# Hybrid attention layer on eight cores: c as one row, shift rows one a step, and work moved from GpSimd to VectorE

**Trace summary.** The page is one execution under the profiler, slowest core; times in us unless marked ns, Lnnn a source line. Parts: engine busy times, 40 slices in busy tenths (PEclk is TensorE's granted clock), DMA queues, the critical chain, the costliest instruction groups (busy, mean ns, idle before and its releaser), DMA issues.

```text
span 236.3 us, 3211 instructions; the slowest of 8 cores (230.8 to 236.5 us)
## 1 busy us (share of the span) xinstructions
PE 212.0 (90%) x1206; PEld 153.7 (65%) x1206; DVE 145.8 (62%) x261; ACT 92.0 (39%) x182; POOL 87.2 (37%) x82
## 2 busy tenths in 40 slices
PE   8389999688999898599999998998999899997992
PEld 8368676356667896477456876887785456774751
DVE  2577855889366995929575627834433777994104
ACT  4243303555148873022243125444413474294100
POOL 0000000097006409956896947868990000000000
PEclk9859999997999999689999999999999999999999
DMA  6799759999942007891310009942311962081002
GB/s 165 221 367 318 264 132 275 335 285 361 289 149 63 3 0 172 297 289 53 119 50 1 0 7 207 320 139 89 119 60 31 291 258 89 3 305 50 0 0 89
DMA packets 9952, 37.00 MB, mean 157 GB/s; under 512 B 1233, under 2 KB 2001, under 8 KB 9042
## 3 DMA queue, kind: packets, MB, share of 16 engines
q1 hardware_dynamic: 9938, 36.82, 50.3%
HBM read 36.29 MB, written 0.52 MB: 156 GB/s over the span
## 4 chain that ended last, share of the span: by engine, by line
PE 62%; DVE 17%; DMA 11%; ACT 4%; issue 2%; SPq 1%; POOL 1%; DVEq 0%; ACTq 0%; POOLq 0%
PE ps L481 10%; PE ps L482 9%; PE ps L483 9%; PE ps L582 6%; PE ps L862 6%; PE ps L828 5%; DMA scale_raw<-in_ada 4%; DMA w_ga_c<-in_w_own 4%; DMA xt<-in_x_t 3%; DVE h_b L1259 3%; PE ps L500 2%; PE ps L818 2%; PE ps L617 2%; DVE stat L1336 2%; PE ps L786 1%
## 5 line engine op out<-in xcount | busy, mean ns | idle before, releaser
L1673 POOL TENSOR_TENSOR gate_row<-gate_row,gate_in 128x512 f32<-128x512 f32 x16 | 21.1, 1317 | 1.3
L481 PE MATMUL ps<-wv,h_a 128*128 128x512 f32 x32 | 15.1, 472 | 7.1 <-DVE wv L1252 4.4
L1670 POOL TENSOR_TENSOR gate_in<-gate_in,small 128x512 f32<-128x512 f32 x16 | 17.1, 1068 | 9.1 <-DMA gate_in<-in_w_gate 9.1
L1629 POOL TENSOR_TENSOR tab_kb<-cos_sin,par 128x512 f32<-128x512 f32 x1 | 1.3, 1292 | 47.2 <-ACT swapped L937 47.2
L918 ACT ACTIVATE wv<-w_raw 128x512 fp32r<-128x512 f32 x8 | 5.0, 629 | 24.6 <-DMA w_raw<-in_w_kv 24.6
L481 PEld LDWEIGHTS ps<-wv,h_a 128*128 128x128 f32 x32 | 6.5, 202 | 12.5 <-DVE h_a L1259 8.5
L481 PE MATMUL ps<-wk,h_b 128*128 128x512 f32 x32 | 14.2, 443 | 0.0
L481 PE MATMUL ps<-wv,h_b 128*128 128x512 f32 x32 | 13.7, 428 | 0.0
L482 PE MATMUL ps<-wv,h_a 128*128 128x512 f32 x32 | 13.6, 424 | 0.0
L1229 DVE SCALAR_TENSOR_TENSOR scale_raw<-scale_raw,silu_rows 128x1024 f32<-128x1024 f32 x8 | 10.2, 1278 | 5.3 <-DMA scale_raw<-in_ada 5.3
L483 PE MATMUL ps<-wv,h_a 128*128 128x512 f32 x32 | 13.5, 422 | 0.0
(11 more groups left out here) (247 smaller groups left out, 570.8 us busy)
## 6 DMA issues: line engine op xcount, KB each, us to landing
scale_raw<-in_ada SPq DMA_DIRECT2D x8, 512.0 KB, 9.8
shift_raw<-in_ada SPq DMA_DIRECT2D x8, 512.0 KB, 7.7
gate_in<-in_w_gate SPq DMA_DIRECT2D x16, 256.0 KB, 2.9
w_raw<-in_w_kv SPq DMA_DIRECT2D x7, 512.0 KB, 6.9
xt<-in_x_t SPq DMA_DIRECT2D x7, 512.0 KB, 8.4
w_qa<-in_w_own SPq DMA_DIRECT2D x1, 2048.0 KB, 10.4
w_qb<-in_w_own SPq DMA_DIRECT2D x1, 2048.0 KB, 17.6
w_o_a<-in_w_out SPq DMA_DIRECT2D x1, 2048.0 KB, 13.3
```

The costliest lines, as they stand in the source:

```text
L481: pe.matmul(o, h_of(slot, 0, k), w[:, k, 0, 0:n], start=(k == 0), stop=False)
L1670: pool.tensor_tensor(gate_in[:, n % 2, :], gate_in[:, n % 2, :], silu_c[:, n // 2:n // 2 + 1].broadcast_to([P, CW]), ALU.mult).then_inc(ga ...
L1673: pool.tensor_tensor(gate_row[:, half], gate_row[:, half], gate_in[:, n % 2, :], ALU.add).then_inc(gate_sum, 1)
```

**Timings so far.**

- time, median of 3 runs: 239.54 us (238.8 to 257.17)
- profiled execution: 238.35 us, span of its slowest core 236.5 us
- busy in the span: PE 212.0 us (90%), DVE 145.8 (62%), ACT 92.0 (39%), POOL 87.2 (37%)
- DMA: 37.00 MB, mean 157 GB/s

**Reference program.**

```python
def layer(x, c, cos, sin):                      # x (1, 1024, 1024), c (1, 1024), all f32
    shift, scale, gate = split(silu(c) @ w_ada + b_ada, 3)
    h = rmsnorm(x, norm_gain) * (1 + scale) + shift
    qa, ka, va, ga, qb, kb, vb, gb = split(h @ w_in)      # 512,128,128,512 | 512,512,512,512
    # A: 8 query heads of 64 on 2 key heads, window of +-128 tokens, a sink logit per head
    qa, ka = rope(rmsnorm(qa), cos, sin), rope(rmsnorm(ka), cos, sin)
    ya = windowed_softmax_with_sink(qa, ka) @ va
    # B: 4 heads, two softmaxes each over all tokens
    qb, kb = rope(rmsnorm(qb), cos, sin), rope(rmsnorm(kb), cos, sin)
    p = softmax(qb @ kb / 8)                               # [head, 2]
    yb = rmsnorm((p[0] - lam * p[1]) @ vb, subln) * 0.8
    y = concat(ya * silu(ga), yb * silu(gb)) @ w_out
    return x + gate * y
```

**Change tried.** c is loaded as one row; ScalarE takes its silu on one partition, TensorE multiplies it by a column of ones into PSUM (between 6 and 14 of the warm-up matmuls, 18 before), VectorE sums the first scale slice against PSUM, and ScalarE copies the rows to SBUF for the later ones. The shift rows are summed and multiplied one a step, k-1 in step k, and the loads of the second and third shift slices are issued one step earlier. The rotary tables, the lows of A's key weights and the gate sums go from GpSimd to VectorE, the gate sums as one operation a slice instead of two and spread over the A stage; the angles are computed in steps 1 to 4. The own row's 1/rms is multiplied and inverted ahead of A's keys and values, into bank 5. The A heads' pieces, two waits of B's first exponentials, and the turns and products of the output change places.

```diff
         ("V", 3, 4), ("A", 0, 6), ("K", 4, 5), ("K", 5, 4), ("QA", OWN, 2), ("Q", OWN, 6), ("K", 6, 7), ("K", 7, 3),
         ("V", 4, 5), ("V", 5, 4), ("V", 6, 5), ("V", 7, 4))
 IN_LOOP = PROJ[0:2] + PROJ[3:7] + PROJ[2:3]
-SHIFTS = ((), (), (0,), (1,), (2,), (3, 4), (5,), (6, 7))
-WARM_UPS = 18
+WARM_UPS = (6, 14)
 DONE = {(kind, s): n + 1 for n, (kind, s, _) in enumerate(PROJ)}
 BANK = {(kind, s): b for kind, s, b in PROJ}
 
...
                     sp.wait_ge(w_row, k - W_SLOTS + 1)
                 sp.dma_start(w_raw[:, k % W_SLOTS, :], w_kv[k]).then_inc(w_in[k % W_SLOTS], 16)
 
-            sp.dma_start(c_in[:, :], c_rows).then_inc(c_loaded, 16)
-            params_load(0, load)
+            sp.dma_start(c_in[0:1, :], c_row).then_inc(c_loaded, 16)
             scale_load(0)
             sp.dma_start(xt[:, 0, 0, :], x_t[0, 0, :, 0, :]).then_inc(x_first, 16)
+            params_load(0, load)
             sp.dma_start(w_raw[:, 0, CW:2 * CW], w_kv[0, :, CW:2 * CW]).then_inc(w_first, 16)
             sp.dma_start(w_raw[:, 0, 0:CW], w_kv[0, :, 0:CW]).then_inc(w_in[0], 16)
             scale_load(1)
...
             x_load(0, 1)
             for k in range(2, NK):
                 scale_load(k)
+                if k == 2:
+                    w_load(k)
+                    shift_load(0)
+                    shift_load(1)
+                    continue
                 w_load(k)
                 if k == 3:
                     x_load(0, 2)
...
                     x_load(0, 3)
                 elif k == 6:
                     sp.dma_start(cst[:, 0:LEAD], consts[:, 0:LEAD]).then_inc(lead_in, 16)
-                if k < 4:
-                    shift_load(k - 2)
-                elif k == 4:
-                    shift_load(2)
-                    shift_load(3)
-                else:
-                    shift_load(k - 1)
+                shift_load(k - 1)
             shift_load(NK - 1)
             sp.dma_start(wkva_raw[:, :, :], w_kva).then_inc(kva_in, 16)
...
-            for n in range(6):
+            for n in range(12):
                 gate_load(n)
             sp.wait_ge(proj_done, DONE["K", NT - 1])
             for place, first, end in w_ga_parts[0:2]:
                 sp.dma_start(place[:, :, :], w_own[2, :, first:end, :]).then_inc(ga_in, 16)
-            gate_load(6)
-            gate_load(7)
             sp.dma_start(w_o[0][:, :, :], w_out[:, 0:NK // 2, :]).then_inc(wo_in[0], 16)
-            for n in range(NK, 2 * NK):
+            for n in range(12, 2 * NK):
                 gate_load(n)
...
             pe.wait_ge(ones_set, 1)
-            for n in range(WARM_UPS):
-                pe.matmul(bank[0][:, 0:P], ones[:, :], ones[:, :], start=True, stop=True)
+            def warm_up(count):
+
+                for n in range(count):
+                    pe.matmul(bank[0][:, 0:P], ones[:, :], ones[:, :], start=True, stop=True)
+
+            warm_up(WARM_UPS[0])
+            for b in (6, 7):
+                take(b, silu_set, 1)
+            pe.wait_ge(silu_row, 1)
+            for n in range(2):
+                last = pe.matmul(bank[6 + n], ones[0:1, :], c_in[0:1, n * CW:(n + 1) * CW], start=True, stop=True)
+            last.then_inc(silu_mm, 1)
+            warm_up(WARM_UPS[1])
 
             for k in range(NK):
                 pe.wait_ge(h_lo[0], k + 1)
...
                             pe.wait_ge(row_first, 1)
-                        for j in SHIFTS[k]:
-                            shift_rows(j)
+                        shift_rows(k - 1)
                     last = three_products(bank[b], s, wk if kind == "K" else wv, k, kind == "V" and k == NK - 1)
...
 
-            project(7, {1: shift_row_spread, 2: shift_row_a, 5: close_first})
+            def last_shift_rows():
+                shift_rows(NK - 1)
+
+            def own_row():
+
+                take(5, own_set, 1)
+                pe.matmul(bank[5][:, OWN_STD:OWN_STD + P], row_of(OWN), std_first[:, :], start=True, stop=True
+                          ).then_inc(own_std, 1)
+
+            project(7, {1: last_shift_rows, 3: shift_row_spread, 4: shift_row_a, 6: close_first})
+            own_row()
             keys_values_a()
 
-            def own_row():
+            def second_squares():
 
                 take(3, v_row_kept, 1)
-                pe.matmul(bank[3][:, OWN_STD:OWN_STD + P], row_of(OWN), std_first[:, :], start=True, stop=True
-                          ).then_inc(own_std, 1)
-
-            def second_squares():
-
-                pe.wait_ge(own_set, 1)
                 for k in range(NK):
                     square_rows(1, k, 3, SSQ2)
 
...
-            project(9, {1: own_row, 5: second_squares})
-            project(10, {0: turns(0), 2: second_std, 4: turns(1)})
-            project(11, {0: turns(2), 3: closing(4, 5), 6: turns(3)})
-            project(12, {0: value_row, 2: turns(ROPE_KA), 6: turns(JOB["K", 4])})
-            project(13, {2: turns(JOB["K", 5]), 6: turns(ROPE_QA)})
-            project(14, {4: turns(ROPE_Q)})
-            project(15, {0: closing(6, 7), 1: first_scores_a, 7: first_turn_a})
-            project(16, {0: turns(JOB["K", 6]), 1: heads_a_1, 4: heads_a_2, 5: turns(JOB["K", 7]), 7: heads_a_3})
-            project(17, {2: heads_a_4, 4: heads_a_5, 7: heads_a_6})
-            project(18, {2: heads_a_7, 5: heads_a_8, 7: sum_gates})
-
...
+
+            project(9, {5: second_squares})
+            project(10, {0: turns(0), 2: second_std, 4: turns(1)})
+            project(11, {0: turns(2), 3: closing(4, 5), 6: turns(3)})
+            project(12, {0: value_row, 2: turns(ROPE_KA), 6: turns(JOB["K", 4])})
+            project(13, {2: turns(JOB["K", 5]), 6: turns(ROPE_QA)})
+            project(14, {4: turns(ROPE_Q)})
+            project(15, {0: closing(6, 7), 1: first_scores_a})
+            project(16, {0: first_turn_a, 1: turns(JOB["K", 6]), 3: heads_a_1, 5: turns(JOB["K", 7]), 6: heads_a_2})
+            project(17, {0: heads_a_3, 4: heads_a_4, 6: heads_a_5})
+            project(18, {2: heads_a_6, 3: sum_gates, 5: heads_a_7, 7: heads_a_8})
...
             turn_b(2)
             gate_b(4, 8)
             values_b(2)
+            turn_y(1, 0, 4, 3)
             turn_b(3)
-            turn_y(1, 0, 4, 3)
             project_out(1, 0, 4, 0)
             values_b(3)
-            for part in (1, 2):
-                project_out(1, 0, 4, part)
+            project_out(1, 0, 4, 1)
             turn_y(2, 4, 7, 7)
-            for part in range(len(OUT_PARTS)):
-                project_out(2, 4, 7, part)
+            project_out(1, 0, 4, 2)
+            project_out(2, 4, 7, 0)
+            project_out(2, 4, 7, 1)
             turn_y(3, 7, 8, 5)
+            project_out(2, 4, 7, 2)
             for part in range(len(OUT_PARTS)):
                 project_out(3, 7, 8, part)
 
         @block.scalar
         def _(act):
             act.wait_ge(c_loaded, 16)
-            act.activation(silu_rows[:, :], c_in[:, :], ACT.Silu).then_inc(silu_set, 1)
+            act.activation(c_in[0:1, :], c_in[0:1, :], ACT.Silu).then_inc(silu_row, 1)
             act.wait_ge(load, 16)
             act.activation(silu_c, param("c"), ACT.Silu).then_inc(setup_act, 1)
 
...
             high_x(0, 0)
             high_w(0, 1)
             high_w(0, 0)
+            act.wait_ge(scale_sum, 1)
+            act.activation(silu_rows[:, :], ps[3][:, :, :].rearrange("p a c -> p (a c)"), ACT.Copy).then_inc(silu_set, 1)
             for k in range(1, NK):
                 if k == 1:
                     high_x(0, k)
...
                 act.wait_ge(b_max, 2 * h + c + 1)
                 if h >= 2:
                     act.wait_ge(b_turn, h - 1)
-                if h == 0 and c == 0:
-                    act.wait_ge(proj_done, len(PROJ))
+                if h < 2 and c == 0:
+                    act.wait_ge(proj_done, DONE["V", NT - 2 + h])
                 act.activation(prob[:, h % 2, c, :], ps[c][:, :, :].rearrange("p a c -> p (a c)"), ACT.Exp,
                                bias=bst[:, 0, 2 * h + c:2 * h + c + 1],
                                accum_out=bst[:, 1, 2 * h + c:2 * h + c + 1]).then_inc(b_exp, 1)
...
             weights_a(6)
             weights_a(7)
             low_product_a(0)
+            high_v(6)
             high_pa(6)
-            high_v(6)
-            high_pa(7)
             copy_gate(0, 3)
             copy_gate(1, 0)
+            high_pa(7)
             high_v(7)
             weights_b(0, 0)
             weights_b(0, 1)
...
             copy_own_gate(gb_done, slice(CW, D), gb_kept)
             act.wait_ge(setup_act, 4)
             act.activation(spare, eps, ACT.Sqrt)
+            copy_y(1, 0, 4, 3)
             high_p(3)
-            copy_y(1, 0, 4, 3)
             for h in range(HB - 1):
                 square_y(h)
             root_y(0, 0, HB - 1)
...
-            dve.wait_ge(load, 16)
-            link(dve.tensor_scalar(param("b_scale"), param("b_scale"), 1.0, None, ALU.add))
-            link(dve.tensor_copy(pos_f, pos_i))
```

(171 more changed lines are left out.)

**Predicted.** Weight slots, freed only after late shift rows, were taken to bound the first steps, VectorE next; TensorE is nearly always busy from 100 us. Gains 5 + 1 + 5 + 0.5 = 11.5 us, 239.5 to 228 us, range 221 to 235.

**Effect.** Faster: a run takes 4.3% less time than it did.

| | before | changed |
|---|---|---|
| time, median | 239.17 us | 229.14 us |
| profiled execution | 238.35 us | 229.65 us |
| span of the slowest core | 236.5 us | 227.5 us |

The ratio of the times is 0.957, with a 95% interval of 0.950 to 0.964: 10 us faster.

What follows compares the result with a forecast made beforehand.

Steps and rivals of the forecast that it cites:

- The eight steps: Projection steps up to about 69 us: one shift row a step frees raw weight slots 5.8 us earlier; gain 5 us.
- The start: Kernel start: 512 KB of c no longer run ahead of the first scale slice; gain 1 us.
- The reciprocal of the own row's rms: Behind the loop: made before A's keys, it removes a 3.9 us wait and 3.2 us of lower clock; 5 kept.
- The lows beside GpSimd: Behind the loop: lows cost VectorE about 2.4 us, but h_b lows no longer run beside GpSimd's; nearly even.
- The gate sums: From 100 us on: they only have to keep up; sixteen operations of about 0.7 us fit into VectorE's idle time.
- The way to a slower end: Gate sums waiting in VectorE's order hold up lows and maxima until 180 us, ending at 246 us; slower 0.04.
- The end: The kernel's tail: gain 0.5 us.

**Why the forecast held, and which of its terms did not.**

The forecast was 228 us for 239.5; 229.14 us were measured. The main cause of the 10 us: the first eight projection steps are 5 us shorter, mostly because one shift row a step frees the raw weight slots a step earlier, and because c as one row, with warm-ups that go on longer, lets the first step run at the full clock. With these two parts put back together the kernel took 232.4 us and the steps 53.8, beside 227.9 and 49.8 for the unaltered change on the same chip. The other half comes from places behind: 1.1 us around the earlier reciprocal, 1.7 in A's heads with the projection after them, 2.2 at the end. The forecast had sized the first and the last of these badly and left the middle one out.

**The eight steps: 5 us forecast, 5.1 measured, by another path, so that the size is in part luck.** The forecast said that one shift row a step lets the weights flow and takes away TensorE's idle time in 36 to 60 us. It does: with this schedule alone in the kernel before, the steps took 52.2 us for 56.8 and the whole 234.3 for 237.8. But the forecast read one row wrongly. It put the 4.0 us wait into 36 to 60 us, and that wait lies before the first product of all, in the kernel before:

```profile
12.13 0.77 PE L481 MATMUL ps<-wv,h_a 128*128 128x512 f32 x1 [3.99 <-DVE wv L1252]
```

The 4.2 us idle in 36 to 60 us are four shorter waits, from 0.7 to 1.4 us, before the shift rows of steps 4 and 5 and before the first products of steps 5 and 6:

```profile
PE ps L481 <- DVE h_a L1259: 2.1, 2, 1.2
PE ps L492 <- DVE small L1245: 2.1, 2, 1.3
```

The price did not stand in the forecast: VectorE now sums the first shift slice in step 1, ahead of the scale slice of step 2, and this slice, issued at 8.19 us behind all the others, landed 15.05 us later. Steps 1 and 2 take 3.8 us more (15.9 for 12.1), steps 3 to 6 6.7 less (23.5 for 30.2). TensorE idles in that stall, and on three cores the clock fell (the slowest had 0.57 in 24 to 36 us); these three end last. The first step, 2.4 us shorter, and the last, 0.5 shorter, make up for the stall: by each core's own difference the eight steps take 50.9 us for 56.8. Neither the 2.4 us nor the 3.8 stood in the forecast's 5.

**The start: 1 us forecast, 0.1 against it measured.** The forecast let c as one row bring the first product forward. It starts where it did (median 12.3 us, 12.2 before), for two different reasons. On the slowest core the first scale slice is in place when the product of ones ends at 6.0 us, but the parameters, now behind a slice of x, arrive at 9.0 us (4.9 before). On this core and three others the last 28 warm-ups ran at the full clock, and the first product came at 11.3 to 11.9 us. On the other four cores the same warm-ups ran mostly at 1.2 GHz, went on to about 13 us and themselves held the first product until 12.7 to 13.4 us, though its operands were ready at 11.6 to 11.9. The slowest core and core 0:

```profile
5.97 3.39 PE L538 MATMUL ps<-ones 128*128 128x128 f32 x28
```

```profile
7.62 5.80 PE L538 MATMUL ps<-ones 128*128 128x128 f32 x28
```

The gain of this part lies in step 0: 4.9 us for 7.3. All eight cores enter it at the full clock (1.00 in 12 to 24 us, 0.78 on the slowest core of before), since TensorE works up to the first product or stops at most 2.5 us ahead of it; before, it had been idle for 3.9 us and more. That fits the two levels, 1.2 GHz idle and 2.4 GHz busy, that the Trainium skill tells of in "TensorE: Matmul & The Clock Gate", Part 1: The HAM clock gate. With c loaded as 128 rows and 18 warm-ups again, and nothing else put back, step 0 took 7.1 us, and yet the whole only 229.86 us, since step 1 then waited less for its shift slice. So c and the shift schedule are partly substitutes: with either put back alone the steps took 51.4 and 51.9 us, with both 53.8 (50.9 and 49.8 us in two profiles of the changed kernel).

**The reciprocal of the own row's rms: 7 us earned and 5 kept were forecast; 6.3 were earned and 1.1 kept by the start of `project(14)`.** This is the step of the forecast that failed most. The wait of 3.9 us did go, and `project(9)` takes 8.0 us for 14.3. The low clock behind the wait went on two cores, the slowest among them (1.00 in 96 to 110 us for 0.77); on the other six it is 0.88 there. But TensorE then arrives at work that GpSimd's rotations and VectorE set the pace of. On both engines, in 97 to 106 us:

```profile
98.66 1.88 POOL L1694 TENSOR_TENSOR rot_late<-kn,tab_kb 128x256 f32<-128x256 f32 x2
98.74 1.20 DVE L1389 TENSOR_TENSOR kn<-kn,rot 128x512 f32<-128x512 f32 x1 [1.18 <-POOL kn L1698]
...
99.86 1.75 DVE L1446 TENSOR_TENSOR h_own<-h_own,r_own 128x1024 f32<-128x1024 f32 x1
...
100.62 2.14 POOL L1698 TENSOR_TENSOR kn<-kn,tab_kb 128x512 f32<-128x512 f32 x1
...
103.84 1.21 DVE L1452 TENSOR_TENSOR h_own<-h_own,small 128x1024 f32<-128x1024 f32 x1
...
105.15 0.63 PE L624 MATMUL ps<-cst,kn 128*128 128x128 f32 x4 [2.92 <-DVE h_own L1452]
```

In VectorE's list the own tokens' h is scaled behind the third rotated sum, which waits for GpSimd. Then comes 2.3 us of other work, and the second part of h ends at 105.1 us; TensorE waits 2.92 us. Projections 10 to 13 take 34.9 us for 29.6. With the reciprocal put back to its old place the kernel took 233.0 us, with `project(9)` 8.8 us longer and the four behind it 5.3 shorter: the part itself is worth 3.2 us at B's first scores, and 4.4 by the times. Most of this is eaten by the rest of the change in these stages, of which no single part was isolated: with the reciprocal late, the stretch from `project(7)` to `project(14)` takes 66.4 us, 2.5 more than the 63.9 of before (sums of 20.0, 16.8 and 29.6, and of 20.0, 14.3 and 29.6).

**The lows beside GpSimd: even, as forecast.** VectorE makes the lows of A's keys itself, and h_b's with no GpSimd operation on two tiles beside them. In the changed kernel:

```profile
74.71 2.35 DVE L1403 TENSOR_TENSOR wkva_lo<-wkva_raw,wkva_hi 128x1024 fp32r<-128x1024 f32 x2
76.97 1.41 DVE L1271 SCALAR_TENSOR_TENSOR h_b<-xt,small,h_b 128x512 fp32r<-128x512 f32 x2
...
83.50 3.96 DVE L1271 SCALAR_TENSOR_TENSOR h_b<-xt,small,h_b 128x512 fp32r<-128x512 f32 x6
```

Each of these eight lows takes 0.65 to 0.74 us. Of the first four of before (5.63 us) only two fell beside GpSimd's two subtractions, and these took 1.50 and 2.89 us; the two behind them took 0.74. The Trainium skill ("SBUF — State Buffer", Who interferes with whom) says that a VectorE instruction with two SBUF inputs contends with a GpSimd one that reads SBUF; the trace agrees, with these 1.50 and 2.89 us for 0.74. `project(7)` to `project(9)` takes 20.2 us for 20.0.

**The gate sums: they had only to keep up, and did; but on GpSimd they would not have.** With them put back there the kernel took 234.8 us, TensorE waited 6.0 us for the last one, and the part is worth 6 us: only because the rest of the change brought TensorE forward, since before it waited 0.4 us for them. On VectorE the sixteen operations took 13.2 us (0.83 each, 0.7 forecast), 2.5 us of waits for slices, and projections 10 to 13 were 0.5 us shorter without them. The way to a slower end that the forecast gave most weight, that these waits would hold up TensorE all the way to 180 us, did not come.

**A's heads: not in the sum, 3.3 us.** Projections 14 to 17, with A's heads between their steps, take 33.5 us for 36.8. They take 33.5 to 33.7 in each altered kernel at full clock that keeps the new order of the heads' pieces (the one with the gate sums on GpSimd among them) and 36.7 in the kernel before with the new shift schedule alone, so it is not the gate sums. The waits of TensorE for the heads' weights (2.2 us before) are gone. That it is the order of the pieces fits this, but is not shown: it was not undone by itself. Projection 18, with more of the pieces and the gates' sum in it, takes 1.2 us more (10.3 for 9.1; 1.4 by the medians of the starts), so 1.7 us of this reach B's first scores.

**The end: 0.5 us forecast, 2.2 measured** (-7.7 us at B's first scores, -9.9 at the end). The waits ahead of the output products of before, in PE's timeline:

```profile
214.36 3.67 PE L862 MATMUL ps<-w_o_a,y_t 128*128 128x512 f32 x8 [1.21 <-issue]
...
224.24 5.43 PE L862 MATMUL ps<-w_o_b,y_t 128*128 128x512 f32 x18 [0.58 <-ACT y_t L1106]
...
230.15 1.99 PE L862 MATMUL ps<-w_o_b,y_t 128*128 128x512 f32 x6 [0.37 <-ACT y_t L1106]
```

and of the changed kernel, where only the first is left, smaller:

```profile
206.82 3.67 PE L873 MATMUL ps<-w_o_a,y_t 128*128 128x512 f32 x8 [0.25 <-issue]
```

1.21 + 0.58 + 0.37 us became 0.25, which is 1.9 of the 2.2 us; the forecast put the whole tail at 0.5 and had not added up these waits. That the new order of turns and products took them away is argued from these rows; it was not undone by itself.

The errors of the terms nearly cancel: 1.1 and 3.9 us too much at the start and behind the reciprocal, 1.7 too little in A's heads with projection 18, 1.7 at the end. 11.5 - 5.0 + 3.4 = 9.9 us.

Open: with c and the schedule put back the eight steps still take 3.0 us less than before (53.8 for 56.8, not measured beside each other). The last shift row, now behind the loop, is 0.5 of it (step 7 takes 6.6 us for 7.1). The tables' move gave 1.2 us in steps 5 and 6 with both kernels at 0.81 of the clock, and what it gives at the full clock was not measured. The rest was not isolated: the angles' steps and the place of the parameters' load were never put back.

**What to carry to other kernels.**

Removing the longest wait of the busiest engine is worth only the distance to the next engine's own pace: before a wait of 3.9 us is booked, follow the engines that feed the stages behind it, and read from their rows when each can be ready. Work that is harmless on a slow engine while others wait can become the limit once they do not, so judge a move to another engine against the new schedule, not the old one. Two parts that relieve the same queue do not add up; undo them singly and together before giving either the gain.

**What was not expected of the hardware.**

All eight cores ran the first step at 2.4 GHz (4.9 us for 7.3), whether TensorE had been idle for 1.8 to 2.5 us ahead of it (four cores) or not at all (four); before, all eight had been idle for 3.9 to 5.9 us, and the step began at 1.2 GHz. The same 28 warm-up products took 3.4 us on the first four and 5.4 to 6.0 on the others, as the clock rose at 4.0 to 4.7 us on the first and at 11.8 to 13.1 us on the others.

A mean over four operations hid what GpSimd did to VectorE: not 1.41 us for each, but 1.50 and 2.89 us for the two beside GpSimd's subtractions (2.40 and 2.85 us long) and 0.74 for the other two.

A granted clock of 0.81 came and went by groups of cores. On the chip on which the kernel before took 249.0 us, one execution with c and the shift schedule put back had six cores at 0.86 in the mean (237.1 to 241.3 us) and two at 0.98 and 1.00 (222.4 and 226.6 us). One of the unaltered change on another chip had two cores at 0.82 (245.2 us), where its fastest four took 221.6 to 225.0. So times are to be compared between executions whose cores were granted the same clock.
